# Four sets of per-head-pair buffers and an interleaved second preparation in a two-layer RWKV-7 / FFN trunk

## The diff under test

- The per-batch buffers that outlive the preparation (`PB`: decay, bonus, gate, y, and the block-diagonal operands) exist four times instead of twice, one set for each head pair of a half. The preparation's temporaries (`PTS`) stay double.
- The first batch's `wkv_phaseA` and `wkv_phaseB` are recorded as one list, the second batch's two preparations as two more, and `play` merges the three so that each advances by the same share of its length. The second batch has nothing merged into its recurrence.
- Two of the three PSUM banks of the transposes in `wkv_phaseA` are now the projection banks 0 and 1, since banks 2 and 7 belong to the preparation.
- `wkv_post` squares into a temporary instead of a buffer of its own (`f0` is gone from `PB`).
- The ring of weight slots has three slots instead of six.

```diff
-NSLOT = 6
+NSLOT = 3
 NPF = 2
...
     PB = []
-    for i in range(NPF):
+    for i in range(4):
...
-        d["f0"] = sb(f"p{i}_f0", [128, W])
...
     def wkv_prep(l, c, pi_, xi, nseq, nsamp):
         B = PB[pi_]
-        PSs = PS[2] if pi_ == 0 else PS[7]
+        PSs = PS[2] if pi_ % 2 == 0 else PS[7]
...
-        PT = PTS[pi_]
+        PT = PTS[pi_ % 2]
...
-        TB = [(PS[4][:, 0:384], "ps4"), (PS[2][:, 0:192].bitcast(BF16), "ps2"), (PS[7][:, 0:192].bitcast(BF16), "ps7")]
+        TB = [(PS[4][:, 0:384], "ps4"), (PS[0][:, 0:192].bitcast(BF16), "ps0"), (PS[1][:, 0:192].bitcast(BF16), "ps1")]
...
             for sub in range(4 // NPF):
-                prs = [(NPF * sub + i, i) for i in range(NPF)]
-                if sub > 0:
-                    rl = []
-                    for xi, pi_ in prs:
-                        P.begin()
-                        wkv_prep(l, 4 * q + xi, pi_, xi, nseq, nsamp)
-                        rl.append(P.end())
-                    P.play(rl)
-                units = [(4 * q + xi, pi_, ch, pi_ * NCH + ch) for xi, pi_ in prs for ch in range(nch)]
+                prs, units = batch_units(sub)
+                P.begin()
                 wkv_phaseA(units)
                 for ch in range(nch):
                     wkv_phaseB(l, [un for un in units if un[2] == ch])
+                lists = [P.end()]
+                if sub + 1 < 4 // NPF:
+                    nprs, _ = batch_units(sub + 1)
+                    for xi, pi_ in nprs:
+                        P.begin()
+                        wkv_prep(l, 4 * q + xi, pi_, xi, nseq, nsamp)
+                        lists.append(P.end())
+                P.play(lists)
```

More of the change, by code:

```diff
@@ L366, in wkv_prep @@
         B = PB[pi_]
-        PSs = PS[2] if pi_ == 0 else PS[7]
-        psk = "ps2" if pi_ == 0 else "ps7"
+        PSs = PS[2] if pi_ % 2 == 0 else PS[7]
+        psk = "ps2" if pi_ % 2 == 0 else "ps7"
         Wt = nseq + nsamp
@@ L371, in wkv_prep @@
         k_ = lambda nm: f"p{pi_}_{nm}"
-        t_ = lambda nm: f"pt{pi_}_{nm}"
-        PT = PTS[pi_]
+        t_ = lambda nm: f"pt{pi_ % 2}_{nm}"
+        PT = PTS[pi_ % 2]
         xr = xs[:, xi, 0:Wt]; xk = xs[:, 4 + xi, 0:Wt]; xv = xs[:, 8 + xi, 0:Wt]
@@ L470, in wkv_phaseB @@
         for (c, pi_, ch, u) in ulist:
-            B = PB[pi_]; bk = ROT[pi_ % 3]
+            B = PB[pi_]; bk = ROT[pi_ % 2]
             info.append(dict(c=c, pi_=pi_, ch=ch, u=u, B=B, bk=bk, pt=PS[bk], sbf=Sb[:, l, c, :], sf=Sf[:, l, c, :], skb=f"Sb{l}_{c}", skf=f"Sf{l}_{c}",
@@ L554, in wkv_post @@
         op("pe", lambda e: e.matmul(PSs[:, 0:Wt], obd64_r, B["yT"][:, 0:Wt], start=True, stop=True), reads=[k_("yT"), "cst"], writes=[psk])
-        op("dve", lambda e: e.tensor_tensor(out=PT["kk"][:, 0:Wt], in0=yTf, in1=PSs[:, 0:Wt], op=ALU.subtract), reads=[psk, k_("yT")], writes=[f"pt{pi_}_kk"])
-        op("act", lambda e: e.activation(out=B["f0"][:, 0:Wt], in_=PT["kk"][:, 0:Wt], func=AF.Square), reads=[f"pt{pi_}_kk"], writes=[k_("f0")])
-        op("pe", lambda e: e.matmul(PSs[:, 0:Wt], obd64_r, B["f0"][:, 0:Wt], start=True, stop=True), reads=[k_("f0"), "cst"], writes=[psk])
@@ L558, in wkv_post @@
-        op("act", lambda e: e.activation(out=PT["kh"][:, 0:Wt], in_=PSs[:, 0:Wt], func=AF.Sqrt, bias=eps_t[:, 1:2]), reads=[psk, "eps"], writes=[f"pt{pi_}_kh"])
-        op("dve", lambda e: e.reciprocal(out=PT["kh"][:, 0:Wt], in_=PT["kh"][:, 0:Wt]), reads=[f"pt{pi_}_kh"], writes=[f"pt{pi_}_kh"])
-        op("dve", lambda e: e.tensor_tensor(out=PT["kk"][:, 0:Wt], in0=PT["kk"][:, 0:Wt], in1=PT["kh"][:, 0:Wt], op=ALU.mult), reads=[f"pt{pi_}_kk", f"pt{pi_}_kh"], writes=[f"pt{pi_}_kk"])
-        op("dve", lambda e: e.tensor_scalar(out=PT["kk"][:, 0:Wt], in0=PT["kk"][:, 0:Wt], scalar1=pvc(l, O_LNW, c), scalar2=pvc(l, O_LNB, c), op0=ALU.mult, op1=ALU.add),
-           reads=[f"pt{pi_}_kk", "pv"], writes=[f"pt{pi_}_kk"])
@@ L563, in wkv_post @@
-        op("dve", lambda e: e.tensor_tensor(out=PT["kk"][:, 0:Wt], in0=PT["kk"][:, 0:Wt], in1=B["bonus"][:, 0:Wt], op=ALU.add), reads=[f"pt{pi_}_kk", k_("bonus")], writes=[f"pt{pi_}_kk"])
-        op("dve", lambda e: e.tensor_tensor(out=PT["kk"][:, 0:Wt], in0=PT["kk"][:, 0:Wt], in1=B["g"][:, 0:Wt], op=ALU.mult), reads=[f"pt{pi_}_kk", k_("g")], writes=[f"pt{pi_}_kk"])
-        op("dve", lambda e: e.tensor_tensor(out=PT["kk"][:, 0:Wt], in0=PT["kk"][:, 0:Wt], in1=sga[xi][:, 0:Wt], op=ALU.mult), reads=[f"pt{pi_}_kk", f"sga{xi}"], writes=[f"pt{pi_}_kk"])
@@ L566, in wkv_post @@
-        op("dve", lambda e: e.tensor_tensor(out=big[:, c, 0:Wt], in0=PT["kk"][:, 0:Wt], in1=ybuf[xi][:, 0:Wt], op=ALU.add), reads=[f"pt{pi_}_kk", f"ybuf{xi}"], writes=[f"big{c}"])
+        op("dve", lambda e: e.tensor_tensor(out=PT["kk"][:, 0:Wt], in0=yTf, in1=PSs[:, 0:Wt], op=ALU.subtract), reads=[psk, k_("yT")], writes=[f"pt{pi_ % 2}_kk"])
+        op("act", lambda e: e.activation(out=PT["cs"][:, 0:Wt], in_=PT["kk"][:, 0:Wt], func=AF.Square), reads=[f"pt{pi_ % 2}_kk"], writes=[f"pt{pi_ % 2}_cs"])
@@ new lines, in wkv_post @@
+        op("pe", lambda e: e.matmul(PSs[:, 0:Wt], obd64_r, PT["cs"][:, 0:Wt], start=True, stop=True), reads=[f"pt{pi_ % 2}_cs", "cst"], writes=[psk])
+        op("act", lambda e: e.activation(out=PT["kh"][:, 0:Wt], in_=PSs[:, 0:Wt], func=AF.Sqrt, bias=eps_t[:, 1:2]), reads=[psk, "eps"], writes=[f"pt{pi_ % 2}_kh"])
+        op("dve", lambda e: e.reciprocal(out=PT["kh"][:, 0:Wt], in_=PT["kh"][:, 0:Wt]), reads=[f"pt{pi_ % 2}_kh"], writes=[f"pt{pi_ % 2}_kh"])
+        op("dve", lambda e: e.tensor_tensor(out=PT["kk"][:, 0:Wt], in0=PT["kk"][:, 0:Wt], in1=PT["kh"][:, 0:Wt], op=ALU.mult), reads=[f"pt{pi_ % 2}_kk", f"pt{pi_ % 2}_kh"], writes=[f"pt{pi_ % 2}_kk"])
@@ new lines, in wkv_post @@
+        op("dve", lambda e: e.tensor_scalar(out=PT["kk"][:, 0:Wt], in0=PT["kk"][:, 0:Wt], scalar1=pvc(l, O_LNW, c), scalar2=pvc(l, O_LNB, c), op0=ALU.mult, op1=ALU.add),
+           reads=[f"pt{pi_ % 2}_kk", "pv"], writes=[f"pt{pi_ % 2}_kk"])
+        op("dve", lambda e: e.tensor_tensor(out=PT["kk"][:, 0:Wt], in0=PT["kk"][:, 0:Wt], in1=B["bonus"][:, 0:Wt], op=ALU.add), reads=[f"pt{pi_ % 2}_kk", k_("bonus")], writes=[f"pt{pi_ % 2}_kk"])
+        op("dve", lambda e: e.tensor_tensor(out=PT["kk"][:, 0:Wt], in0=PT["kk"][:, 0:Wt], in1=B["g"][:, 0:Wt], op=ALU.mult), reads=[f"pt{pi_ % 2}_kk", k_("g")], writes=[f"pt{pi_ % 2}_kk"])
@@ L568, in mixer @@
+        op("dve", lambda e: e.tensor_tensor(out=PT["kk"][:, 0:Wt], in0=PT["kk"][:, 0:Wt], in1=sga[xi][:, 0:Wt], op=ALU.mult), reads=[f"pt{pi_ % 2}_kk", f"sga{xi}"], writes=[f"pt{pi_ % 2}_kk"])
+        op("dve", lambda e: e.tensor_tensor(out=big[:, c, 0:Wt], in0=PT["kk"][:, 0:Wt], in1=ybuf[xi][:, 0:Wt], op=ALU.add), reads=[f"pt{pi_ % 2}_kk", f"ybuf{xi}"], writes=[f"big{c}"])
     def mixer(l, ti, nseq, nsamp):
@@ L638, in mixer, with batch_units @@
             P.play(rec_lists)
+            def batch_units(sub):
+                prs = [(NPF * sub + i, NPF * sub + i) for i in range(NPF)]
+                units = [(4 * q + xi, pi_, ch, (pi_ % 2) * NCH + ch) for xi, pi_ in prs for ch in range(nch)]
+                return prs, units
             for sub in range(4 // NPF):
-                prs = [(NPF * sub + i, i) for i in range(NPF)]
-                if sub > 0:
-                    rl = []
-                    for xi, pi_ in prs:
-                        P.begin()
-                        wkv_prep(l, 4 * q + xi, pi_, xi, nseq, nsamp)
-                        rl.append(P.end())
-                    P.play(rl)
-                units = [(4 * q + xi, pi_, ch, pi_ * NCH + ch) for xi, pi_ in prs for ch in range(nch)]
+                prs, units = batch_units(sub)
+                P.begin()
                 wkv_phaseA(units)
```

## The program it belongs to

```python
def _swiglu(x, w_in, w_out):
    gate, up = jnp.split(x @ w_in, 2, axis=-1)          # 1024 -> 2 * 2816
    return (jax.nn.silu(gate) * up) @ w_out             # 2816 -> 1024

def _wkv_step(S, inp):                                  # per head, S is 64 x 64
    r_t, w_t, k_t, v_t, a_t, b_t = inp
    Sa = jnp.einsum('bhvk,bhk->bhv', S, a_t)
    S = S * w_t[:, :, None, :] + Sa[..., None] * b_t[:, :, None, :] + v_t[..., None] * k_t[:, :, None, :]
    y = jnp.einsum('bhvk,bhk->bhv', S, r_t)
    return S, y

for l in range(2):
    x = x + 0.5 * _swiglu(_rmsnorm(x), ...)
    proj = _rmsnorm(x) @ w_in                           # 1024 -> 8448
    # r, k, v, decay, a, g from token-shifted columns of proj
    S_T, y = lax.scan(_wkv_step, wkv0, (r, decay, kh, v, -kk, kk * a))
    y_a = (groupnorm(y) * lnx_w + lnx_b + bonus) * g
    y_b = gb * conv3(gc * hc)
    x = x + (sigmoid(gate_a) * y_a + sigmoid(gate_b) * y_b) @ w_o
    x = x + 0.5 * _swiglu(_rmsnorm(x), ...)
```

## Where the time went without the edit

| | |
|---|---|
| time, median of 2 runs | 11853.04 us (11843.31 to 11862.77) |
| profiled execution | 11742.77 us, span of its slowest core 11741.2 us |
| spans of the 8 cores | 11436.4 to 11741.2 us, mean granted TensorE clock 0.736 to 0.747 |
| busy, share of the span | PE 57%, PEld 36%, DVE 42%, ACT 29%, POOL 6% |
| chain that ended last | PE 40%, DVE 15%, issue 13%, DMA 11%, ACT 9%, SPq 8% |
| loads of weight blocks from the cache | 456 of 1024 KB, 6.9 us from issue to landing; 192 of 704 KB, 6.4 us |

### Its profile

One profiled execution on the slowest core, in us unless ns is written; L12 is line 12 of the kernel. 1 busy time (PEld: TensorE's weight loads), 2 busy tenths in 40 slices (PEclk: granted clock), 3 DMA queues, 4 the chain that ended last, 5 costly groups with the idle time before them and its releaser, 6 DMA issues.

```text
span 11741.2 us, 153197 instructions; the slowest of 8 cores (11436.4 to 11741.2 us)
## 1 busy us (share of the span) xinstructions
PE 6638.1 (57%) x46056; PEld 4244.4 (36%) x46056; DVE 4963.1 (42%) x10582; ACT 3408.2 (29%) x8642; POOL 676.2 (6%) x1166
## 2 busy tenths in 40 slices
PE   0565655768666685766667576666756232442325
PEld 0343333435344353434434353343534111231113
DVE  0263263463535536264553636455462141411414
ACT  0142142342423334243333424334342111111111
POOL 0000100001000000000000000000000000000000
PEclk9877676777677777877778787787877565675556
DMA  4846946204122131412214141221316949399392
GB/s 27 162 89 113 184 88 120 92 34 143 41 91 76 53 123 41 138 58 75 85 51 134 41 136 52 76 92 48 128 41 132 23 27 29 42 98 23 26 31 62
DMA packets 766778, 917.83 MB, mean 78 GB/s; under 512 B 567792, under 2 KB 655984, under 8 KB 697888
## 3 DMA queue, kind: packets, MB, share of 16 engines
q0 software_dynamic: 316064, 763.44, 27.8%
q1 hardware_dynamic: 449920, 144.59, 16.1%
HBM read 897.16 MB, written 126.10 MB: 87 GB/s over the span
## 4 chain that ended last, share of the span: by engine, by line
PE 40%; DVE 15%; issue 13%; DMA 11%; ACT 9%; SPq 8%; another core or an unknown queue 4%; DVEq 0%; ACTq 0%; POOL 0%; POOLq 0%
PE ps L299 23%; SPq L115 8%; PE ps L454 3%; DVE arena L461 3%; ACT arena L459 2%; DMA ws<-wcache 2%; DMA ws<-f1i 1%; DMA arena<-swkv 1%; PE ps L455 1%; PE ps L526 1%; PE ps L447 1%; DVE xn L313 1%; PE ps L457 1%; PE ps L456 1%
## 5 line engine op out<-in xcount | busy, mean ns | idle before, releaser
L299 PE MATMUL ps<-xn,ws 128*128 128x320 bf16 (+3 forms) x17360 | 2762.4, 325 | 915.0 <-DVE xn L313 310.6
L299 PEld LDWEIGHTS ps<-xn,ws 128*128 128x128 bf16 (+1 forms) x17360 | 1811.5, 108 | 1851.9 <-issue 1097.0
L461 DVE CAST arena<-ps 128x384 bf16<-128x384 f32 x1584 | 878.6, 558 | 697.2 <-PE ps L454 265.0
L299 PE MATMUL ps<-big,ws 128*128 128x320 bf16 (+1 forms) x5824 | 905.5, 325 | 352.0 <-DVE big L566 122.0
L454 PE MATMUL ps<-arena 128*128 128x128 bf16 x3168 | 717.7, 227 | 532.2 <-DVE arena L461 301.4
L459 ACT ACTIVATE arena<-ps 128x384 bf16<-128x384 f32 x1584 | 765.4, 493 | 794.2 <-PE ps L455 574.0
L331 DVE TENSOR_TENSOR big<-ps,tmpA 128x320 bf16<-128x320 f32 (+1 forms) x616 | 292.7, 475 | 1359.7 <-PE ps L299 1326.1
L299 PEld LDWEIGHTS ps<-big,ws 128*128 128x128 bf16 x5824 | 617.7, 108 | 643.4 <-issue 382.5
L526 PE MATMUL ps<-arena,cstt 128*128 128x512 f32 x320 | 220.8, 842 | 1110.6 <-DVE arena L523 1109.0
L457 PE MATMUL ps<-arena 128*128 128x128 bf16 x3168 | 732.2, 231 | 5.2 <-issue 5.2
L456 PE MATMUL ps<-arena,identb 128*128 128x128 bf16 x3168 | 731.4, 231 | 2.2 <-issue 2.2
(11 more groups left out here) (190 smaller groups left out, 10987.9 us busy)
## 6 DMA issues: line engine op xcount, KB each, us to landing
ws<-wcache POOLq DMA_DIRECT2D x456, 1024.0 KB, 6.9
ws<-wcache POOLq DMA_DIRECT2D x192, 704.0 KB, 6.4
wcache<-ws SPq DMA_DIRECT2D x76, 1024.0 KB, 9.0
ws<-wi POOLq DMA_DIRECT2D x32, 1024.0 KB, 24.6
ws<-wcache POOLq DMA_DIRECT2D x60, 512.0 KB, 5.2
wcache<-ws SPq DMA_DIRECT2D x32, 704.0 KB, 10.5
ws<-f1i POOLq DMA_DIRECT2D x20, 1024.0 KB, 32.1
ws<-f2i POOLq DMA_DIRECT2D x20, 1024.0 KB, 13.5
```

The source lines that it names most:

```text
L299: op("pe", lambda e, k=k, pt=pt: e.matmul(pt[0:M, 0:Wt], wv[:, k, col:col + M], rhs_fn(k), start=(k == 0), stop=(k == nk - 1)), reads=[f"w ...
L461: op("dve", lambda e: e.tensor_copy(out=UB[:, u, 256:640], in_=pt[:, 0:384]), reads=[f"ps{bk}"], writes=[f"ub{u}"])
```

## Timing with the edit

New time over old: 1.063, so slower.

The changed kernel took 12444.19 us (median of 11 runs, 12304.94 to 12598.87) beside 11757.51 us of the kernel before (10 runs, 11591.08 to 11933.87): ratio 1.063, 95% interval 1.0541 to 1.0719. It is slower by 6%, outside the range that was given. (Now and then the cores of one die run at a lower clock, so that the medians here hold more than the profiled runs; ratios leave such runs out.)

A forecast was written before the change was run, and what follows sets the result against it. It took the mixer's exposed preparation chain and PE's stalls for weight loads as what counts: 11853 - 350 + 290 + 50 + 100 = 11943 us, given as 11930, between 11640 and 12230.

The forecast's parts named there:

- the range that was given: Whole kernel: 11640 to 12230 us around 11930; chances 0.13 faster by over 2%, 0.62 within 2%, 0.25 slower.
- 290 + 50 + 100 = 440: Ring of three slots: predicted losses of 290 us in FFNs, about 50 in mixer projections, 100 in first and last tiles.
- where it had 350: Mixer: merging the second batch's preparation saves 12 to 13 us each time, 28 times, about 350 us.
- That the preparation stood in the open for 25 us and would go away: Mixer, once per half: the second batch's preparation, a DVE, ACT and PE chain of 25 us, moves into phases A and B.
- That half of it would come back in phases A and B, leaving 12 to 13 us: Mixer: in-order engines, added PE work and long DVE instructions return half of the 25 us; 12 to 13 us saved.
- That the ring of three would make TensorE stall 2.7 us per step, 12 us per FFN, 290 us in all: FFN's first product: up block wanted 2.6 us after its request, takes 5.2; 24 FFNs behind the first tile lose 290 us.
- the landing time of 5.2 us: FFN's first product: the time the next up block's load was taken to need after its request.
- That nothing but the wait would be paid: FFN's first product: the 290 us counted only PE's stalls of 2.7 us per step, with no other term.
- That the first tile and the last would lose 100 us together and the mixers' projections 50: Ring of three: slower loads and other traffic cost first and last tiles 100 us together; mixer projections lose about 50.
- the two effects did not cancel: Whole kernel: merging gain and ring loss were expected to nearly cancel, slightly to the slow side, at 11930 us.

## Review

### Why the prediction was wrong

The main cause of the 6.3%: with three weight slots instead of six, the FFN's loads can no longer be requested a step ahead, and TensorE stands still for each of them. With the ring of three alone, and nothing else changed, the kernel took 12615.78 us, ratio 1.0858; with four slots and nothing else changed, 11740.88 us, ratio 1.0083. TensorE lost time twice, in the waits themselves and by the lower clock behind them. The merged preparation works in the other direction and gave part of it back. In the span of the median core of each profiled execution the ring alone costs 1030 us, where the prediction had 290 + 50 + 100 = 440, and the merging returns 325, where it had 350.

**That the preparation stood in the open for 25 us and would go away** was right. The gap between the first batch's closing part and the second batch's phase A fell from 25.4 us to nothing.

**That half of it would come back in phases A and B, leaving 12 to 13 us** was right in mechanism and slightly high. Phase A grew by 13.9 us and phase B by 2.9, the closing part shrank by 1.6, and 10.5 us were left per half. For all 28 halves together the estimate was nearly met: on the median of the eight cores the mixers took 363 us less with the merging than with the ring of three alone (8068.1 against 8431.2), where 350 were forecast. Timeline of DVE in the merged phase A of the changed kernel:

```profile
8435.98 0.56 DVE L460 CAST arena<-ps 128x384 bf16<-128x384 f32 x1 [0.67 <-PE ps L453]
8436.45 4.15 DVE L396 RECIPROCAL pt_t<-pt_t 128x320 f32<-128x320 f32 x2
8440.52 0.49 DVE L460 CAST arena<-ps 128x384 bf16<-128x384 f32 x1
```

Two reciprocals stand for 4.15 us between two evictions, and TensorE waits for the second: PE's longest wait for this eviction rose from 1.2 to 4.7 us, and the sum of these waits in the middle tiles from 250.6 to 352.0 us. That is 5 us per half, of the 16.8 by which the two phases grew; the rest was not taken apart.

**That the ring of three would make TensorE stall 2.7 us per step, 12 us per FFN, 290 us in all** is the step that failed, by the size of the wait and by a term for the clock that it lacked. The place and the reason were right, the size was not: the middle FFN lengthened by 26 us on the mean and by 33 us where it had run at full clock, all FFNs together by 803 us on the slowest core and by 835 on the median one. Its sum was also loose: 5.2 less 2.6 is 2.6, and five waits of that are 13 us, not 12. Three things were missed. First, the landing time of 5.2 us came from a stretch at the end of an FFN. From issue to the end of the wait it was 6.6 us (8005.46 to 8012.06), with the next gate block's load issued 1.1 us behind it; over a whole FFN of the kernel before, the trace gives 7.4 us for the 1024 KB loads. Second, the slot's release is not free: the gate block's last matmul starts at 8004.8 and POOL issues the load at 8005.46, 0.7 us later, and at full clock the 16 matmuls that cover it last 2.34 us, not the 2.6 that were read where the granted clock was 0.81. So 0.7 + 6.6 - 2.34 = 4.96 us, the wait in the trace. There were five such waits and a sixth in the second product, 24.3 us in all, where the sum had 12.

**That nothing but the wait would be paid** is the third thing missed: the sum had no term beside the wait. Behind each of the five waits of 3.4 to 5.7 us TensorE worked at a granted clock of 0.50 for 2.9 to 5.5 us, where the product before ran through without a stop, 64 matmuls in 8.77 us. The four whole steps took 10.30 to 11.56 us, and with the short one 10.5 us were lost per FFN. The run in which TensorE did useless matmuls during the waits shows that it is the standing still that brings it: the granted clock stood at 1.00 in the two steps looked at, these went to 9.09 and 8.85 us, and the middle FFN from 118.0 to 111.5. The Trainium skill, "TensorE: Matmul & The Clock Gate", section "HAM oscillation — how this bites in real kernels", tells of the same pattern, waits for loads between bursts of matmuls that let the gate close, so that each burst starts cold; this trace agrees, with a granted clock of 0.50 at the start of each of the five bursts.

**That the first tile and the last would lose 100 us together and the mixers' projections 50** was low at the edges. The first tile's FFNs lost 113 us. The last tile was 229 us longer: there the loads meet many small transfers, and PE's waits for weight loads went from 169.5 to 438.4 us, for the small matrices of the preparation from 56.5 to 205.7. First the kernel before, then the changed one, in the last tile:

```profile
PE ps L526 <- DVE arena L523: 1109.0, 33, 240.4
PE ps L299 <- DMA ws<-wcache: 169.5, 28, 12.5
...
PE ps L382 <- DMA p_lora<-wg: 56.5, 2, 31.2
```

```profile
PE ps L525 <- DVE arena L522: 836.8, 33, 183.4
PE ps L298 <- DMA ws<-wcache: 438.4, 62, 27.5
PE ps L381 <- DMA p_lora<-wg: 205.7, 13, 34.9
```

Part of it is returned by the sample work, which waits less. The other cores settle whose the cost is. On the median of the eight, the last tile took 286 us more than before with the ring of three alone, 206 more with the merging as well, and 120 more with four slots and two sets: the merging takes 80 us off here too. How the last tile's transfers share out their time was not tried apart. In the mixers, the ring of three alone cost 78 us in the middle tiles of the slowest core and 226 in all tiles of the median one; 50 were expected for all.

In sum the two effects did not cancel. Per the traces: FFNs +803, mixers -76 (in the middle tiles -210 from the merging and about +80 from the ring), start and final norms -19, which is +707.

### What to carry to other kernels

Count a ring's slots in steps of the consumer, not in bytes: if one step uses two blocks at once, four slots keep the next pair in flight and three do not, and the cost comes as a step (1.008 against 1.086), not in proportion. Size the exposed wait as release plus landing under the traffic of that stage minus the matmuls that cover it, and where TensorE then stands still for 4 to 6 us, add the slow matmuls behind it: here over 40% again (10.5 on 24.3 us). When a change needs SBUF, ask first what the buffer that pays for it was hiding: the preparation gained 10.5 us per half, and one slot, or bf16 for two of the new buffers, decided whether that was kept.

### What the runs showed of the hardware

- In a middle FFN of the changed kernel, each wait of 3.4 to 5.7 us on TensorE is followed by 2.9 to 5.5 us of work at a granted clock of 0.50; with 30 matmuls (4.24 us) in the wait whose result nobody reads, the two steps looked at had 1.00. More work made the kernel faster: 12249.9 us of profiled span instead of 12448.3.
- Without any stop in the product the granted clock can still be lower: FFNs of the kernel before with the same matmuls took 98.8 us at a mean of 0.79 and 85.2 at 0.94. The runs do not show why.
- A load of 1024 KB took 6.6 us from issue to the end of the consumer's wait, with a second one issued 1.1 us behind it. From 8005.4 to 8007.1 us nothing moved (0 GB/s), then 286 GB/s up to the end of the wait and 232 in the 3 us behind it: about 2.1 MB, which is both loads. The Trainium skill, "SBUF — State Buffer", section "The DMA setup-cost knee (why "@ 1 MiB" ≠ asymptote)", gives about 330 to 340 GB/s for a transfer of 1 MiB, an estimate of 3.1 us; the 6.6 us measured are twice that, but the estimate is for one transfer and these were two that shared the time, so this trace does not test the page's rate. For the wait in this kernel the measured 6.6 us is what counts.
- In the last tile of the kernel before, 261104 of 275759 DMA packets were under 512 bytes and a 1024 KB load took 27.6 us from issue to landing (median), where the middle tiles had 34240 of 113413 and 6.5 us. In the changed kernel single waits for weight loads reached 27.5 us there and for a 32 KB matrix 34.9 us, where the middle tiles' longest wait for weights was 6.1 us.
